# Retention tiles of the second sequence distributed differently over the attention superblocks

### Which function is being tuned?

```python
def stick_breaking_block(q, k, v, q_start):
    z = einsum('bqhd,bkhd->bhqk', q, k) * (HEAD_DIM ** -0.5)
    strict = (k_pos[None, :] < q_pos[:, None])[None, None]
    log_beta = log_sigmoid(z)
    log_keep = where(strict, log_sigmoid(-z), 0.0)
    later = cumsum(log_keep, axis=3, reverse=True) - log_keep
    a = where(strict, exp(log_beta + later), 0.0)
    return einsum('bhqk,bkhd->bqhd', a, v)

def retention_chunk(q, k, v, s, log_gamma):
    scores = einsum('bihd,bjhd->bhij', q, k) * intra
    o = einsum('bhij,bjhe->bihe', scores, v) + einsum('bihd,bhde->bihe', q, s) * decay_read
    s_new = s * exp(log_gamma * n) + einsum('bjhd,hj,bjhe->bhde', k, decay_write, v)
    return o, s_new

# for the prompts (2048 frames each) and the samples (16 frames on a cache of 2048):
h = rms_norm(x, norm_pre)
q_sb, k_sb, v_sb, gate_sb, q_r, k_r, v_r, gate_r = split(h @ w_in)   # 8 heads of 128 each
o_sb, o_r = stick_breaking(q_sb, k_sb, v_sb), retention(rope(q_r), rope(k_r), v_r)
y = concat(head_norm(o_sb) * silu(gate_sb), head_norm(o_r) * silu(gate_r))
x = x + rms_norm(y @ w_out, norm_post)
```

### Which lines change?

The number of retention tiles given to each superblock of the second sequence changes: one in the second superblock (it was two), five in the sample superblock (three), five in the third (unchanged), six in the fourth (seven). The sum stays 17. No instruction is added or removed; the order of the steps changes for all engines.

```diff
-RET_QUOTA = ({0: 0, 1: 2, 2: 5, 3: 9}, {0: 0, 1: 2, 4: 3, 2: 5, 3: 7})
+RET_QUOTA = ({0: 0, 1: 2, 2: 5, 3: 9}, {0: 0, 1: 1, 4: 5, 2: 5, 3: 6})
```

### Where does the old version spend its time?

The page is one execution under the profiler, slowest core; times in us unless marked ns, Lnnn a source line. Parts: engine busy times, 40 slices in busy tenths (PEclk is TensorE's granted clock), DMA queues, the critical chain, the costliest instruction groups (busy, mean ns, idle before and its releaser), DMA issues.

```text
span 3625.4 us, 73665 instructions; the slowest of 8 cores (3563.7 to 3625.4 us)
## 1 busy us (share of the span) xinstructions
PE 3160.4 (87%) x21336; PEld 1852.2 (51%) x21336; DVE 1454.8 (40%) x3670; ACT 1898.1 (52%) x3864; POOL 1069.1 (29%) x1720
## 2 busy tenths in 40 slices
PE   3699999999999995997788796988979897989898
PEld 2355565555556552444454454555545554555444
DVE  3344444444444442443243343343434343444222
ACT  4465665656566663443455464654646464656222
POOL 0032323323242332233132232222223332323333
PEclk8799999999999997998899898999989998999999
DMA  7554333425343457677674548456373837554675
GB/s 161 100 67 59 46 57 52 64 41 67 47 61 50 54 90 124 212 252 173 72 83 59 70 53 86 50 62 68 47 89 51 97 51 77 64 76 80 156 194 161
DMA packets 657235, 319.27 MB, mean 88 GB/s; under 512 B 485904, under 2 KB 614928, under 8 KB 652432
## 3 DMA queue, kind: packets, MB, share of 16 engines
q0 software_dynamic: 412800, 117.45, 34.5%
q1 hardware_dynamic: 237952, 182.16, 18.2%
q10 hardware_dynamic: 6096, 14.94, 1.2%
HBM read 343.57 MB, written 88.34 MB: 119 GB/s over the span
## 4 chain that ended last, share of the span: by engine, by line
PE 71%; DMA 8%; ACT 7%; issue 7%; DVE 4%; POOL 1%; SPq 1%; ACTq 0%; DVEq 0%; POOLq 0%
PE pb L1163 13%; PE pb L1254 12%; PE pb L1035 11%; PE pb L1056 11%; PE pb L1175 6%; PE pb L1082 3%; DMA arena<-w_in 3%; DMA arena<-cv 3%; PE pb L1108 3%; PE pb L1111 3%; PE pb L1131 3%; ACT arena L1322 1%; DMA arena<-xp 1%; ACT arena L1342 1%; PE pb L1074 1%
## 5 line engine op out<-in xcount | busy, mean ns | idle before, releaser
L1163 PE MATMUL pb<-arena 128*128 128x384 bf16 (+1 forms) x4224 | 815.5, 329 | 34.2 <-DMA arena<-w_in 30.5
L1322 ACT ACTIVATE arena<-pb 128x512 f32<-128x512 f32 (+3 forms) x680 | 352.7, 519 | 602.0 <-PE pb L1085 292.2
L1035 PE MATMUL pb<-arena 128*128 128x256 bf16 x4096 | 525.1, 280 | 36.8 <-DVE arena L1439 20.0
L1163 PEld LDWEIGHTS pb<-arena 128*128 128x128 bf16 (+1 forms) x4224 | 395.6, 99 | 285.1 <-issue 46.5
L1056 PE MATMUL pb<-arena 128*128 128x512 bf16 (+1 forms) x2432 | 521.8, 356 | 17.1 <-DVE arena L1528 10.6
L1254 PE MATMUL pb<-arena 128*128 128x512 bf16 (+1 forms) x2112 | 466.6, 382 | 0.4 <-DVE arena L1610 0.4
L1035 PEld LDWEIGHTS pb<-arena 128*128 128x128 bf16 x4096 | 402.9, 100 | 119.3 <-issue 39.4
L1328 ACT ACTIVATE arena<-arena 128x512 bf16<-128x512 f32 (+3 forms) x680 | 377.5, 555 | 107.9 <-DVE arena L1497 11.7
L1497 DVE TENSOR_TENSOR arena<-arena 128x512 bf16<-128x512 bf16 (+3 forms) x576 | 225.5, 392 | 472.9 <-PE pb L1111 402.6
L1342 ACT ACTIVATE arena<-pb 128x512 bf16<-128x512 f32 (+3 forms) x680 | 348.4, 512 | 50.2 <-PE pb L1111 31.6
L1682 POOL CAST arena<-arena 128x128 bf16<-128x128 f32 x240 | 70.0, 292 | 993.4 <-DVE arena L1558 924.8
(11 more groups left out here) (129 smaller groups left out, 4236.8 us busy)
## 6 DMA issues: line engine op xcount, KB each, us to landing
arena<-w_in POOLq DMA_DIRECT2D x128, 512.0 KB, 8.7
arena<-xp SPq DMA_DIRECT2D x32, 1024.0 KB, 8.4
arena<-xp SPq DMA_DIRECT2D x128, 256.0 KB, 4.4
yp<-arena SPq DMA_DIRECT2D x128, 256.0 KB, 3.3
arena<-rope SPq DMA_DIRECT2D x264, 64.0 KB, 2.8
kp<-arena SPq DMA_DIRECT2D x128, 128.0 KB, 2.4
vp<-arena SPq DMA_DIRECT2D x128, 128.0 KB, 3.5
ytd<-arena SPq DMA_DIRECT2D x128, 128.0 KB, 2.1
```

Of the source, the lines that this page charges most:

```text
L1035: i = mm(proj(n)[:, u * 256:(u + 1) * 256], hT[:, dc, tt * 128:(tt + 1) * 128], wring[ws[0]][:, dc, 128:384], start=dc == 0, stop=dc == ND ...
L1163: i = mm(proj(n)[0:w, 0:384], hT[:, dc, tt * 128:tt * 128 + w], wring[ws[0]][:, dc, 0:384], start=dc == 0, stop=dc == NDC - 1)
L1322: af(out=e_, in_=src, func=AF.Exp, bias=0.0).then_inc(S("e_done"), 1)
```

### How long did it take before?

| | before |
|---|---|
| median of three runs | 3601.72 us |
| profiled execution | 3626.98 us |
| its span, slowest core (core 4); all cores | 3625.4 us; 3563.7 to 3625.4 us |
| granted TensorE clock, core 4 | 0.952 |
| busy: TensorE, ScalarE, VectorE, GpSimd | 87%, 52%, 40%, 29% |
| DMA queue q0 (cache and weight loads) | 117.45 MB, 34.5% of 16 engines' span |
| the same queue between 2200 and 2260 us | 4.14 MB, 79.2% |
| one value load in the chain that ended last | from 2234.44 us, 21.91 us |
| cache value loads, issue to landing | 6.2 / 8.8 / 22.7 us (min / median / max) |

### What was predicted before the run?

TensorE was taken to be starved in the sample superblock, waiting for cache values and ScalarE. Terms of -29, -11 and +12 us gave -28 us, taken as -26 us: 3576 us, range 3554 to 3600.

### Faster or slower?

New time over old: 1.0116, so slower.

The changed kernel is slower: 3653.04 us, median of four runs, against 3605.13 us for the kernel before in the same comparison. The ratio is 1.0116, 95% interval 1.0082 to 1.015, so about 42 us on 3605. The forecast was 3576 us, in a range from 3554 to 3600.

A forecast was written before the change was run, and what follows sets the result against it.

The forecast's parts named there:

- TensorE is starved for cache values in the sample superblock, and more independent work hides part of it.: Sample superblock: two more retention tiles per head hide part of TensorE's wait for cache values, 29 us over six heads.
- More filler between key transposes takes 11 us off their wait for ScalarE.: Sample superblock: more filler between key transposes takes a third off their 32.3 us wait for ScalarE, 11 us.
- The second and fourth superblocks, which give the tiles away, lose cover, 12 us and no more, because ScalarE has room there.: Second and fourth superblocks: a third is added to the 35.1 us that scores waited on the exponential, 12 us.
- The sum, -28 us.: Slowest core: -29 - 11 + 12 = -28 us, taken as -26 us since cores with shorter cache waits gain less.
- Only the filler moves; the sum has no term for anything else.: Second sequence: two tiles, 8.1 us per head, go into the sample superblock; nothing is removed, and three terms make the sum.
- The way to the slower side: Sample superblock and donors: filler delays cache loads' issue, donors stall for ScalarE, near 3618 us; slower by over 0.3%: 0.09.

### Why was the prediction wrong?

The main cause of the loss is a load that the forecast did not look at. Once per head ScalarE copies the sample states, which SyncE loads in the same step, tied to retention tile 6. With the new shares this step stands at the start of the third superblock, one tile earlier than before. ScalarE waited 47.1 us per core for that load and not 10.5, and it held back the attention exponentials that TensorE needs: in the third superblock alone, which gave no tile away, TensorE's wait for them went from 11.9 to 40.6 us (core 5). With the copy alone put three tiles later, and the new shares kept, the kernel took 0.9966 of the time of the kernel before (0.9917 to 1.0015), where it had taken 1.0116 (1.0082 to 1.015), about 42 us more. With the old shares, and only the load and copy one tile earlier, it took 1.0087 (1.0035 to 1.014), about 31 us more.

- *TensorE is starved for cache values in the sample superblock, and more independent work hides part of it.* Right in kind. The forecast took 29 us off; the mean of eight cores fell by 17 us (46.0 to 28.9), and by 19 us (39.6 to 20.5) between old and new shares when the copy stood three tiles later in both. The forecast read its 72.0 us from the slowest core of one execution; the eight cores had from 33.3 to 72.0 us. That core did fall by 41 us, but two others then had 47.8 and 47.9 us.
- *More filler between key transposes takes 11 us off their wait for ScalarE.* Wrong: 33.4 to 37.4 us on average.
- *The second and fourth superblocks, which give the tiles away, lose cover, 12 us and no more, because ScalarE has room there.* Right in kind, too small: with no state load waited for, the exponential's wait rose by 20 us (27.1 to 47.1), on core 5 by 12 us in the second superblock and 8 us in the fourth. ScalarE was busy for 26.92 of 53 us, but the chain of exp, ln, exp per block is what TensorE waits for, and a busy share does not show its length.
- *The sum, -28 us.* With the copy three tiles later in both kernels, so that no state load is waited for, the terms measured as -19 (cache values), +20 (exponential) and +4 us (key transposes), and all waits together came to +2 us: 183.3 against 181.2. The two times cannot be told apart, 0.9991 with the new and 1.0002 with the old shares, each against the kernel before. So even without that wait the promised gain of 26 us was not there; the cover was moved, and the waits moved with it.
- *Only the filler moves; the sum has no term for anything else.* This is the step that failed and turned the sign. The schedule ties other steps to the tile number, the state load among them. In the changed kernel the exponential's wait grew by 44.6 us (35.1 to 79.7). About 20 us of that are lost cover, by the two kernels with the copy three tiles later; the rest goes when the copy is put later.
- *The way to the slower side: the filler delays the cache loads as much as it fills, and the donors stall at every block, near 3618 us.* Donor stalls came (20 us), the delay of cache loads did not outweigh the fill (that wait fell), and the real way to 3653 us was another.

The Trainium skill, on the page "DMA: Bandwidth & Descriptors" (section "Queues, rings and completion order"), says that each DMA engine takes turns, packet by packet, between the queues that have work for it. No view here shows the turns themselves, but the slow landings had GpSimd's queue beside them. On core 0 of the changed kernel a state load of SyncE's queue, issued at 2028.42 us, landed after 8.3 us while the packets of GpSimd's queue added up to 102.5% of 16 engines' time; in the kernel before one issued at 2050.73 us, with no packet of that queue until it had landed, took 3.1 us. The share alone does not set the time: with 72.1% beside it a load issued at 2850.97 us in the kernel before took 3.9 us. The page "Trainium Architecture — The Big Picture" (section "Inside one NeuronCore") of the Trainium skill says that each engine has its own instruction stream and meets the others only through semaphores. The changed kernel's trace shows what that means for an early wait: ScalarE did nothing for 11.98 us in front of the copy, and the scores that TensorE had finished lay ready behind it.

The wait for the states has two parts: of the 47.1 us of the mean core 16.0 passed before the load was issued and 31 until it landed (in the kernel before 3.9 and 6.6). What stays open is why so many loads landed slowly. In the second and third heads they came 8 to 11 us after the issue of the last cache load, and 17 to 20 us after it in the kernel before; in the heads behind them the two kernels hardly differ in this, and yet single loads took 8.6 us. Open too is one tile moved from the second superblock to the sample superblock and nothing else: the waits did not grow (197.7 against 197.2 us), the wait for the states was 17.8 us, and still the mean span of the cores was 28 us longer over six executions, at a clock of 0.954 and not 0.958. In the profiled one 13.4 us of the excess had already come about in the first sequence, whose code is the same.

### What carries over to other kernels?

When work is redistributed in a static schedule, look for every step that is tied to a counter of the moved work, and check where each lands, above all a load whose consumer follows it at once on an engine with a critical chain. Issue such a load at one step and consume it several steps later: moving the copy by three tiles took the wait from 47.1 us to 0, and the times of the two ways to share the tiles could no longer be told apart. And before counting on a shorter wait, take its mean over all cores, and ask what the donors' engines wait for, not how busy they are.

### What was unexpected of the hardware?

The same load of 256 KB took from 2.7 us to land (kernel before, core 2) to 14.5 us (with the load one tile earlier, core 5). The wait for cache values differed by a factor of two and more among eight cores that run the same program: 33.3 to 72.0 us before, 12.7 to 47.9 us in the changed kernel. Profiles of two variants with nearly the same waits (197.2 and 197.7 us) differed by 22 us in mean span (3586.9 and 3609.3 us). Attention of the second sequence, the stretch that the variants order differently, began 14.0 us later in the longer one (1754.4 against 1740.4 us) and took 8.2 us more. In the first sequence, whose code is the same, the granted clock between 200 and 400 us was 0.85 on four of the eight cores in the longer one and 1.00 on all in the other; no run here shows what set it. The length of the changed stretch itself is the better measure.
